# Other buffers for the last residual and expert rows, and epsilon added on VectorE, in a layer with 32 experts

### Which function is being tuned?

```python
def run_block(args):
    xb, e = args
    hid = jax.nn.silu(xb @ w_gate[e]) * (xb @ w_up[e])
    return hid @ w_down[e]

y_rows = lax.map(run_block, (x_rows, block_expert)).reshape(n_rows, D_)
out = jnp.zeros((T, D_), u.dtype).at[row_tok].add(y_rows * row_w[:, None].astype(u.dtype))
...
h = h + hier_moe(...)
return rmsnorm(h, norm_final)[:, N_META:]    # y * lax.rsqrt(mean(y*y) + 1e-6) * g
```

### What was edited?

The last stage's tiles change places. h_last moves from gate_lo0 and up_lo0 onto up_hi and down_hi, so its loads wait for the up product of the last expert and the down product of the one before, where they waited for the up product of the one before. y_lower and y_upper become one tile y_last over all four of the gate and up low buffers. The low part of the last down matrix is made by VectorE ahead of the last hidden product, not behind it. Five gathers of y_upper are issued ahead of the norms, not six. The addition of epsilon moves from ScalarE to VectorE, and VectorE adds one row block ahead of the norms, not two.

```diff
-            assert NTR * D <= 2 * KD * DE and KE * D <= KD * DE
-
-
-            h_in = nc.alloc_sbuf_tensor_at("h_last", [P, NTR, D], F32, offset=rows_at)
-            y_lower = nc.alloc_sbuf_tensor_at("y_lower", [P, NTR, D], F32, offset=rows_at + 8 * KD * DE)
-            y_upper = nc.alloc_sbuf_tensor_at("y_upper", [P, NTR, D], F32, offset=h_at + 4 * KD * DE)
+            assert NTR * D <= 2 * KD * DE and 2 * NTR * D <= 4 * KD * DE
+
+            h_in = nc.alloc_sbuf_tensor_at("h_last", [P, NTR, D], F32, offset=h_at + 4 * KD * DE)
             down_hi_last = nc.alloc_sbuf_tensor_at("down_hi_last", [P, KE, D], F32R, offset=h_at)
+            y_in = nc.alloc_sbuf_tensor_at("y_last", [P, 2, NTR, D], F32, offset=rows_at)
...
-
-                    sp.wait_ge(sem("up_done"), NE - 1)
+                    sp.wait_ge(sem("up_done"), NE)
+                    sp.wait_ge(sem("down_done"), NE - 1)
                     for t in range(NTR):
                         sp.dma_start(h_in[:, t, :], h2_dram[t * P:(t + 1) * P, :]).then_inc(sem(f"h_last_loaded{t}"), 16)
...
-                    AHEAD = 6
+                    AHEAD = 5
...
-                        act.activation(y_lower[:, t, :], h_in[:, t, :], ACT.Square, scale=D ** -0.5, accum_out=rms[:, 0, t:t + 1]
+                        act.activation(y_in[:, 0, t, :], h_in[:, t, :], ACT.Square, scale=D ** -0.5, accum_out=rms[:, 0, t:t + 1]
                                        ).then_inc(sem("last_mean_square"), 1)
-                        act.wait_ge(sem("last_mean_square"), t + 1)
-                        act.activation(rms[:, 1, t:t + 1], rms[:, 0, t:t + 1], ACT.Copy, bias=1e-6).then_inc(sem("rms_in"), 1)
...
                         if not last:
                             low("gate", e + 1, 1 - b)
                             turned_x(e + 1)
+                        else:
+                            low("down", e, b)
                         whole_hid(e)
-                        if last:
-                            low("down", e, b)
...
                     add_rows(0)
-                    add_rows(1)
                     for t in range(NTR):
-                        if t + 2 < NTR:
-                            add_rows(t + 2)
+                        dve.wait_ge(sem("last_mean_square"), t + 1)
+                        dve.tensor_scalar(rms[:, 1, t:t + 1], rms[:, 0, t:t + 1], 1e-6, None, ALU.add, ALU.bypass
+                                          ).then_inc(sem("rms_in"), 1)
+                        if t + 1 < NTR:
+                            add_rows(t + 1)
                         last_norm(t)
```

More of the change, by code:

```diff
@@ L2447, in bring_lower @@
                     def bring_lower(t, index, rows, loaded):
-                        pool.indirect_dma_start(y_lower[:, t, :], None, rows, bass.IndirectOffsetOnAxis(ap=index, axis=0)
+                        pool.indirect_dma_start(y_in[:, 0, t, :], None, rows, bass.IndirectOffsetOnAxis(ap=index, axis=0)
                                                 ).then_inc(sem(loaded), 16)
@@ L2468, in bring_y @@
                     def bring_y(t):
-                        pool.indirect_dma_start(y_upper[:, t, :], None, y_dram,
+                        pool.indirect_dma_start(y_in[:, 1, t, :], None, y_dram,
                                                 bass.IndirectOffsetOnAxis(ap=slots[:, 1, t:t + 1], axis=0)
@@ L2572, in _ @@
                         act.wait_ge(sem("h3_ready"), t + 1)
-                        act.activation(y_lower[:, t, :], h_in[:, t, :], ACT.Square, scale=D ** -0.5, accum_out=rms[:, 0, t:t + 1]
+                        act.activation(y_in[:, 0, t, :], h_in[:, t, :], ACT.Square, scale=D ** -0.5, accum_out=rms[:, 0, t:t + 1]
                                        ).then_inc(sem("last_mean_square"), 1)
-                        act.wait_ge(sem("last_mean_square"), t + 1)
-                        act.activation(rms[:, 1, t:t + 1], rms[:, 0, t:t + 1], ACT.Copy, bias=1e-6).then_inc(sem("rms_in"), 1)
                         if t >= 1:
                             act.wait_ge(sem("out_ready"), t)
-                            act.dma_start(out[(t - 1) * P:t * P, :], y_upper[:, t - 1, :]).then_inc(sem("out_stored"), 16)
+                            act.dma_start(out[(t - 1) * P:t * P, :], y_in[:, 1, t - 1, :]).then_inc(sem("out_stored"), 16)
                     act.wait_ge(sem("out_ready"), NTR)
-                    act.dma_start(out[(NTR - 1) * P:NTR * P, :], y_upper[:, NTR - 1, :]).then_inc(sem("out_stored"), 16)
+                    act.dma_start(out[(NTR - 1) * P:NTR * P, :], y_in[:, 1, NTR - 1, :]).then_inc(sem("out_stored"), 16)
                 @block.vector
@@ L2750, in add_lower @@
                     def add_lower(t, done):
-                        dve.scalar_tensor_tensor(h_in[:, t, :], y_lower[:, t, :], lower_weight[:, 0, t:t + 1], h_in[:, t, :], ALU.mult, ALU.add
+                        dve.scalar_tensor_tensor(h_in[:, t, :], y_in[:, 0, t, :], lower_weight[:, 0, t:t + 1], h_in[:, t, :], ALU.mult, ALU.add
                                                  ).then_inc(sem(done), 1)
@@ L2779, in add_rows @@
                         dve.wait_ge(sem(f"upper_loaded{t}"), 16)
-                        dve.scalar_tensor_tensor(h_in[:, t, :], y_upper[:, t, :], lower_weight[:, 1, t:t + 1], h_in[:, t, :], ALU.mult, ALU.add
+                        dve.scalar_tensor_tensor(h_in[:, t, :], y_in[:, 1, t, :], lower_weight[:, 1, t:t + 1], h_in[:, t, :], ALU.mult, ALU.add
                                                  ).then_inc(sem("h3_ready"), 1)
@@ L2785, in last_norm @@
                         dve.wait_ge(sem("rms_ready"), t + 1)
-                        dve.scalar_tensor_tensor(y_upper[:, t, :], h_in[:, t, :], rms[:, 2, t:t + 1], gain[:], ALU.mult, ALU.mult
+                        dve.scalar_tensor_tensor(y_in[:, 1, t, :], h_in[:, t, :], rms[:, 2, t:t + 1], gain[:], ALU.mult, ALU.mult
                                                  ).then_inc(sem("out_ready"), 1)
```

### What does the profiler show before the change?

One profiled execution on the slowest core, in us unless ns is written; L12 is line 12 of the kernel. 1 busy time (PEld: TensorE's weight loads), 2 busy tenths in 40 slices (PEclk: granted clock), 3 DMA queues, 4 the chain that ended last, 5 costly groups with the idle time before them and its releaser, 6 DMA issues. The chain is left out here.

```text
span 1554.1 us, 32619 instructions
## 1 busy us (share of the span) xinstructions
PE 1426.6 (92%) x14222; PEld 1225.4 (79%) x14222; DVE 1023.9 (66%) x1174; ACT 698.9 (45%) x678; POOL 563.2 (36%) x198
## 2 busy tenths in 40 slices
PE   5999999999989899998999858999999999999990
PEld 4899999999988777687778637788888888888870
DVE  5456555444213656666577536999989899777757
ACT  4434442212212112121222126777777777777752
POOL 1001101000000000000000027777787878999975
PEclk9999999999997999999999869999999999999995
DMA  5124354543429732333232329999999999999968
GB/s 206 42 96 140 120 157 131 158 127 111 130 63 343 253 106 96 105 130 132 69 115 72 111 90 423 413 405 408 411 412 402 407 400 406 416 413 420 413 249 326
DMA packets 113575, 366.24 MB, mean 236 GB/s; under 512 B 10896, under 2 KB 70672, under 8 KB 100384
## 3 DMA queue, kind: packets, MB, share of 16 engines
q1 hardware_dynamic: 100640, 318.33, 54.2%
q0 software_dynamic: 6912, 25.17, 4.6%
q10 hardware_dynamic: 5904, 20.97, 3.3%
HBM read 295.47 MB, written 68.98 MB: 235 GB/s over the span
## 5 line engine op out<-in xcount | busy, mean ns | idle before, releaser
L1085 PE MATMUL ps<-u_hi,w_hi 128*128 128x352 f32 (+1 forms) x720 | 239.4, 332 | 6.9 <-DVE u_lo L736 6.8
L1085 PE MATMUL ps<-u_lo,w_hi 128*128 128x352 f32 (+1 forms) x720 | 235.0, 326 | 0.0
L1085 PE MATMUL ps<-u_hi,w_lo 128*128 128x352 f32 (+1 forms) x720 | 234.0, 325 | 0.0
L2426 POOL TENSOR_TENSOR down_lo<-down_raw,down_hi 128x1024 fp32r<-128x1024 f32 x31 | 151.2, 4878 | 62.2 <-ACT down_hi L2495 62.2
L2426 POOL TENSOR_TENSOR gate_lo<-gate_raw,gate_hi 128x1024 fp32r<-128x1024 f32 x32 | 161.4, 5045 | 22.1 <-ACT gate_hi L2495 22.1
L2593 DVE TENSOR_TENSOR down_lo<-down_raw,down_hi 128x3072 fp32r<-128x3072 f32 x31 | 125.5, 4049 | 41.8 <-ACT down_hi L2495 41.8
L1085 PEld LDWEIGHTS ps<-u_hi,w_hi 128*128 128x128 f32 x720 | 138.6, 193 | 13.9 <-issue 10.6
L2593 DVE TENSOR_TENSOR gate_lo<-gate_raw,gate_hi 128x3072 fp32r<-128x3072 f32 x32 | 130.8, 4086 | 13.7 <-ACT gate_hi L2495 13.4
L1085 PEld LDWEIGHTS ps<-u_lo,w_hi 128*128 128x128 f32 x720 | 138.6, 192 | 0.0
L1085 PEld LDWEIGHTS ps<-u_hi,w_lo 128*128 128x128 f32 x720 | 138.5, 192 | 0.0
L2593 DVE TENSOR_TENSOR up_lo<-up_raw,up_hi 128x3072 fp32r<-128x3072 f32 x32 | 126.0, 3937 | 15.1 <-ACT up_hi L2495 14.7
(11 more groups left out here) (397 smaller groups left out, 3041.7 us busy)
## 6 DMA issues: line engine op xcount, KB each, us to landing
down_raw<-in_moe_w_down SPq DMA_DIRECT2D x32, 2048.0 KB, 11.0
gate_raw<-in_moe_w_gate SPq DMA_DIRECT2D x31, 2048.0 KB, 10.5
up_raw<-in_moe_w_up SPq DMA_DIRECT2D x31, 2048.0 KB, 9.6
tm_rows<-tm_stage SPq DMA_DIRECT2D x32, 512.0 KB, 3.3
y_slots<-y_out ACTq DMA_DIRECT2D x31, 512.0 KB, 11.6
w_raw<-in_w_in SPq DMA_DIRECT2D x30, 512.0 KB, 3.7
tm<-tm_rows SPq DMA_DIRECT2D x8, 1792.0 KB, 9.2
y_slots<-h_t SPq DMA_DIRECT2D x15, 512.0 KB, 7.8
```

What stands on the lines that cost most here:

```text
L1085: mm = pe.matmul(z_of(n, r_), w[n % 3][:, k_, :], a[:, k_, c0:c1], start=(k_ == 0 and i == 0), stop=(k_ == KD - 1 and i == 2))
L2426: pool.tensor_tensor(lo[e % 2][:, cut:, :], raw[e % 2][:, cut:, :], hi[:, cut:, :].bitcast(F32), ALU.subtract).then_inc(sem(f"{name}_lo2_r ...
```

### How fast was the old version?

| | |
|---|---|
| time, median of 3 runs | 1552.86 us (1552.07 to 1555.97) |
| the profiled execution | 1555.97 us, span 1554.1 us |
| TensorE busy | 1426.6 us (92%) |
| VectorE busy | 1023.9 us (66%) |
| ScalarE busy | 698.9 us (45%) |
| GpSimd busy | 563.2 us (36%) |
| DMA | 366.24 MB, mean 236 GB/s |

### What did the forecast say?

It took the tail to be set first by the store of the next-to-last expert's rows, then by VectorE. 4.5 + 0.4 + 1.7 = 6.6 us on 1552.9 gave 1559 us, between 1554 and 1563.

### Did it help?

New time over old: 1.0089, so slower.

The changed kernel took 1571.59 us (median of 6 runs) against 1557.62 us for the kernel before in the same sessions: ratio 1.0089, 95% interval 1.0065 to 1.0111, so 10 to 17 us slower. The profiled execution spans 1569.7 us against 1554.1. Busy time differs from before by at most 4.9 us on any engine (GpSimd; under 2 us on the others); nearly all of the 15.6 us are waits. TensorE's last product ended at 1514.55 us before, 39.6 us ahead of the end of the span.

A forecast was written before the change was run, and what follows sets the result against it.

The forecast's parts named there:

- the order of the split: Last stage: the last down matrix's split, now ahead of the last hidden product on VectorE, may hold TensorE 0.4 us.
- the late loads: Tail: h_last loads share the DMA engines with store and first gathers; gathers 3 to 6 us later, VectorE's chain 4.5 us.
- the norms: Final norms: eight small epsilon additions on VectorE and a wait for the first mean square add about 1.7 us.
- Five gathers ahead cost nothing: Last stage: gathering five instead of six blocks ahead was claimed to cost nothing.

### Why was the prediction wrong?

The kernel became 14 us slower (10 to 17) because three delays follow one another on the way to the last norm, 15.4 us in the traces: 4.3 us because VectorE makes the low part of the last down matrix ahead of a small product that TensorE waits for, 6.9 us because 4.2 MB of h_last are loaded beside the store and the gathers instead of before them, and 4.2 us in the loop of the final norms.

The prediction named the right direction (slower, in the last stage) and all three places, but forecast 6.6 us. The step that failed most is the order of the split, which it put at 0.4 us; the late loads and the norms it put too small. Its time of 1559 us has another 4.8 us of error from its base: it stood on 1552.86 us, and the kernel before took 1557.62 in the runs of the comparison.

**The order of the last down split: forecast 0.4 us, measured 4.4.** This step was wrong, not only small. It assumed that the last down load, freed of the h_last loads behind it, would land 3 us earlier, and the split start earlier with it. ScalarE could begin on that matrix at 1499.47 instead of 1499.46, and VectorE's split started at 1503.13 in both kernels. VectorE worked in the order of its program: the hidden product, which before the change ran at 1501.84, when its operands came, now waited behind the split until 1506.41. TensorE stood still for 2.6 us at the transpose of that product, and then ran eight products at 1.2 instead of 2.4 GHz (granted clock 0.55 over the 3.8 us behind the gap). In one execution with the same gap the clock stayed at full level and the delay was 2.8 us instead of 4.3, so about 1.5 us of it is the clock. With only the old order back, the end of the last norm came 4.4 us earlier.

**The late loads of h_last: forecast 4.5 us, measured 6.9.** This is the largest part of the loss. The mechanism was the one named: the loads compete with the store of expert 30's rows and with the gathers behind it. But the prediction had the old loads long finished when the tail began, and that was misread: before the change they ran until about 1511, and the 276 GB/s that it took for other traffic between 1507 and 1512 were mostly these loads. The change left the DMA engines idle from 1500 to 1513, where before they moved 420 and then 340 GB/s, and put the loads into a stretch that then ran full (410 GB/s from 1518 to 1524). With only the old places (and with them the early loads) put back, the time from the copy of expert 30's rows out of PSUM to the first gather fell from 10.1 to 3.9 us, and the lower adds ended 6.9 us earlier. With only the old order of the split put back, so that the loads are late but the store is issued as early as before, the first gather starts 5.8 us later than before the change, inside the forecast 3 to 6 us, but the lower adds end 6.8 us later, not 4.5: the gathers themselves are slower too. With the loads held back until the store had landed, the first gather started 6.3 us sooner and the adds still ended 1.1 us later, so freeing the store alone does not win the time back. The Trainium skill, page "DMA: Bandwidth & Descriptors", section "Issuing engines are not separate DMA queues", says that transfers started by different engines run on the same 16 DMA engines and interleave; the trace agrees, since loads from SyncE's queue stretched a store from ScalarE's from 2.5 to 8.7 us.

**The norms: forecast 1.7 us, measured 4.2.** The prediction counted eight additions of epsilon at 0.1 us each and a wait of 1.2 us at the start (2.0 us by its own items, set down as 1.7), and left out GpSimd's power, its raising of mean square plus epsilon to -0.5, which stands between epsilon and the norm. VectorE's and GpSimd's lines of the kernel after, one cycle:

```profile
1555.44 0.15 DVE L2788 TENSOR_SCALAR rms<-rms 128x1 f32<-128x1 f32 x1
1555.50 1.28 DVE L2776 SCALAR_TENSOR_TENSOR h_last<-y_last,lower_weight,h_last 128x1024 f32<-128x1024 f32 x1
1557.29 1.28 DVE L2782 SCALAR_TENSOR_TENSOR y_last<-h_last,rms,norm_final_rows 128x1024 f32<-128x1024 f32 x1 [0.51 <-POOL rms L2473]
...
1555.66 1.52 POOL L2473 TENSOR_TENSOR rms<-rms,minus_half 128x1 f32<-128x1 f32 x1 [1.53 <-DVE rms L2788]
```

One cycle of the kernel before:

```profile
1542.27 1.28 DVE L2780 SCALAR_TENSOR_TENSOR h_last<-y_upper,lower_weight,h_last 128x1024 f32<-128x1024 f32 x1
1543.59 1.28 DVE L2786 SCALAR_TENSOR_TENSOR y_upper<-h_last,rms,norm_final_rows 128x1024 f32<-128x1024 f32 x1
...
1541.72 1.04 POOL L2475 TENSOR_TENSOR rms<-rms,minus_half 128x1 f32<-128x1 f32 x1 [1.47 <-ACT rms L2577]
```

The power on one column takes 0.55 us beside an idle VectorE. Where it begins while VectorE is in a 1.28 us operation, it ends 0.4 us after that operation. In the changed kernel it begins 0.16 us after the addition has begun, so it takes 1.52 us, the norm waits 0.51 us for it, and a row block costs 3.05 us instead of 2.51. With epsilon back on ScalarE and all else as changed, the power waited out an addition only about every second time and the norms took 23.1 us instead of 26.3; with two blocks ahead but epsilon on VectorE they still took 25.3; with both put back the cycle was 2.5 us. So it is the moment at which the power is released (3.2 us), more than the distance of looking ahead (1.0 us), that costs the time; each of these two numbers is from one execution. The Trainium skill, page "SBUF — State Buffer", section "Who interferes with whom", states that a VectorE instruction with two SBUF inputs contends with a GpSimd instruction that reads SBUF, and calls the shared port pair an exclusive lock. The trace agrees, with 1.52 us against 0.55 beside an addition with two SBUF inputs; that it is this port was not tested apart.

**Five gathers ahead cost nothing: true of the changed kernel, for a reason not seen.** No wait for the upper gathers shows in its trace, but its loop is slow. With the norms put back and five gathers ahead, VectorE waited 1.66 us for a gather and the norms took 23.9 us instead of 22.1. Whether six gathers ahead remove that wait was not tried.

In the traces the path adds up: 4.3 us until the last-but-one down product is done, 5.3 more to the first gather, 1.6 more to the end of the lower adds and 4.2 in the norms are 15.4. Putting back one part wins 4.4 us (order), 6.9 (places) and 2.2 (norms, with the wait for a gather left), so of these 15.4 us the last part is only in part confirmed by its own kernel. The timed runs confirm the parts weakly. Against the kernel before, the ratios are 1.0079 with the old order, 1.0067 with the old places and 1.0073 with the old norms, where the full change has 1.0089. At face value that wins 1.6, 3.4 and 2.5 us, less than the traces say of the first two. The intervals are 0.2 to 0.3% to either side, about 3 to 5 us, and do not separate the parts. The division into parts rests on the traces, one execution each.

### What carries over to other kernels?

Before moving a bulk load behind an event, look at what the DMA engines do in the stretch it leaves and in the stretch it enters: these 4 MB left some 11 us of DMA time unused and went into a full stretch, and holding them until the store had landed did not buy the time back. On an engine that works in order, do not put an operation whose input is still on its way ahead of a small one that another engine waits for. And if one engine's small result passes through GpSimd back to VectorE, see what VectorE is doing in the moment that GpSimd begins; here a small operation released 0.16 us into a 1.28 us one took 1.52 us instead of 0.55.

### What did the runs show of the hardware?

- The last 2 MB down load was ready for ScalarE 8.9 to 9.1 us after its issue in the six executions with no h_last load issued behind it, and 9.1 and 9.5 us after it in the two with 4 MB of them behind it in the same queue: the later loads of the queue slowed the earlier one by 0.6 us at most.
- A 512 KB store from ScalarE's queue took 8.7 us from the end of its issue to the first gather beside loads that had been issued 1 us earlier from SyncE's queue (up to 9.3 us in other executions of this order), 3.4 us where it met only the last of such loads, and 2.5 us in the two kernels where it met none.
- An idle gap of 2.6 to 3.1 us on TensorE was followed by half clock (1.2 GHz) in five executions, with a mean granted clock of 0.55 to 0.65 over the 3.8 us behind the gap, and in one, with a gap of 2.6 us, the clock stayed at full level (2.4 GHz).
